# Token-major gates, 64-column products, four more ring places and an opening in half panels, in a hybrid decoder layer on 8 cores

## The chip, the cores and the metric

The kernel runs on one Trainium2 chip, on 8 of its cores at once. The cores do not exchange anything: each writes its own 64 of the 512 tokens and computes what it needs of the others itself. The metric is the device time in microseconds of the slowest core. It is measured over several executions of the program; one more execution is taken with the hardware profiler, and that is the one whose rows are read here.

## The reference

One decoder layer with model width 1024 over 512 tokens, in float32:

```python
x = x + 0.5 * swiglu(rms_norm(x, g1), w_gate, w_up, w_down)              # FFN 1, inner width 2816
h = rms_norm(x, mix_norm)
z, xbc, dt, q, k, v, q_idx, k_idx, w_idx, g_ssm, g_att = split(h @ w_in)
y_ssm = mamba2_branch(z, xbc, dt, ...)    # conv4 over time, chunked scan, y * silu(z), group RMSNorm
y_att = dsa_branch(q, k, v, q_idx, k_idx, w_idx)
merged = sigmoid(g_ssm) * (y_ssm @ w_branch_ssm) + sigmoid(g_att) * (y_att @ w_branch_attn)
x = x + merged @ w_out
x = x + 0.5 * swiglu(rms_norm(x, g2), ...)                               # FFN 2
out = rms_norm(x, final_norm)
```

`dsa_branch` scores all keys with 8 small indexer heads, keeps the 128 best causal keys of each query and does grouped attention on them (16 heads of 64, 4 key/value heads, a distance penalty with a slope per head). `mamba2_branch` has 32 heads of 64 in 4 groups, state 128, chunks of 128 tokens.

## The kernel before

**Tokens and weights.** Each core rotates the sequence so that its own 64 tokens (OWN) end a causal window of T = 512. What later tokens need of earlier ones (FFN 1, the key, value, B and x parts of `w_in`) is computed for the whole window on every core; all else for the own 64 alone. Weights come as 240 panels, `P0` to `P239`, each 128 x 1024 float32 or 512 KB (some a little less), in the order in which the steps use them. The SP queue issues all of them (L543) into a ring of raw slots: `RAW_SLOTS` says how many slots there are from the start and which are added once a step has freed some other buffer. A load waits for the panel that was in its slot before, for that panel's matmuls (`panel_done`) or, where the panel is split, for the split (`lo_done`).

**Two ways to multiply.** *Window* steps (up1, down1, key, B, x; `window`, L1308 to L1310) multiply by 512 columns in three fast passes: aH·wH, aL·wH and aH·wL, where H and L are the high and the low part of a float32. ScalarE (ACT) makes wH of a panel (L688), VectorE (DVE) wL = raw − wH (L942), up to AHEAD = 5 panels ahead and in a ring of 4 places. *Own* steps (`own`, L1332) hold the activations of 64 tokens as the stationary side, once for each half of 64 output rows, and move the raw panel past them: 8 products of 256 columns for a panel. Their results are token-major (token on the partition), so a *turn* follows: ACT copies the bank to `tm` (L736, for own steps times the row's norm factor), TensorE transposes `tm` by two products with the identity (L1425), and ACT or DVE takes the result, as a rule with a function: sigmoid for the gates (`gT`, L829), silu for z (`zs`), a scaling for q (into `qbd`, block-diagonal with zeros).

**Stages, in the table of steps `MIXER_ON` and in `STEPS`.** Opening: x arrives in four quarters (`xT`), `up1.0` starts on each block of x as ACT (aH, L759) and DVE (aL, L1057) have split it. The FFN 1 to about 389 us. The mixer to about 650 us: window steps x.0 to x.15 and B, C with small steps in between. The names used in the text: `logit.k` (L1484) is two heads' logits, `ptr.k` (L1489) the transpose of their probabilities, which ACT copies to `pT` (L891); `pv.k` (L1495) the product with the values, copied to `oS`; `y.g` (L1474, L1475) the scan's output of a group; `gss` and `csq` sums over partitions by a product with ones. The tail: ssm (with yS), att, out, up2 and down2, own steps throughout, and the final norm.

**What sets the order.** Each engine runs the one table `STEPS` in its order and its own list within a step; ACT and DVE do the splits of the panel AHEAD steps on ahead of the step's own work. `HOLD` names the steps ahead of which the splits are held back. Eight PSUM banks go round; a step waits in `enter` until the bank's last reader is done. All engines are in order: an instruction that waits holds up what is behind it.

## Time and profile before

| quantity | value |
|---|---|
| median of 3 runs | 770.91 us (770.62 to 771.76) |
| the profiled execution | 771.06 us |
| its span, slowest core (core 6) | 769.3 us |
| spans of cores 0 to 7 | 764.6, 768.8, 764.5, 768.6, 767.5, 766.9, 769.3, 764.9 us |
| granted TensorE clock of the cores | 0.992 to 0.999 |
| busy, share of the span | PE 742.0 us (96%), DVE 344.5 (45%), ACT 268.0 (35%), POOL 112.2 (15%) |
| HBM read | 126.64 MB, mean 165 GB/s |
| products L1308, L1309, L1310 with aH, aL | 536 of each, 217.9, 213.6 and 213.4 us |
| own products L1332 with raw and aS | 704, 84.4 us |

The span is the time between the first and the last instruction of a core; the execution's own time has about 1.8 us around it. An engine's busy time adds up what its instructions took, while the chain of waits follows the work back from the end. "Idle before <-X" in brackets is how long an engine stood still ahead of a row and what released it. The granted clock of TensorE is given as a share of full speed. In a table by windows "(x52)" is the count of instructions in that stretch. In a row of a timeline several like instructions are put together ("x32"); the start is that of the first. A product in plain float32 shows as two records.

### The profile page before, as it was taken

The page shows a single profiled execution, that of the slowest core. Times are in us where ns is not written, and L with a number is a line of the kernel's source. Part 1 is how long each engine was busy: PE and PEld are TensorE (multiplying, and loading weights), DVE is VectorE, ACT ScalarE, POOL GpSimd, SP SyncE. Part 2 cuts the span into 40 slices and gives each one's busy share as a digit, 9 for nine tenths or more (in the row PEclk, how much of TensorE's full clock was granted, in tenths as well). Part 3 has the DMA queues.
Part 4 walks back from the last instruction along what each step waited for, and adds up shares of the span by engine and source line. Part 5 has one row for each costly group of instructions (what it writes and reads, how often), then busy time and mean ns, then how long its engine had stood idle before and what let it go on. Part 6 is the DMA issues. An engine that isn't in the chain of part 4 may idle for free.

```text
span 769.3 us, 9782 instructions; the slowest of 8 cores (764.5 to 769.3 us)
## 1 busy us (share of the span) xinstructions
PE 742.0 (96%) x3902; PEld 562.1 (73%) x3902; DVE 344.5 (45%) x488; ACT 268.0 (35%) x384; POOL 112.2 (15%) x134
## 2 busy tenths in 40 slices
PE   7999999999999999999999999999999999999866
PEld 6788888888888888888887677777677866556433
DVE  3743333433333333343345778978676455220001
ACT  4732322232232222232231355356756454121002
POOL 4121222122222200000033003031021012000000
PEclk9899999999999999999999999999999999999999
DMA  8333222322322233222256273744535698999995
GB/s 233 129 110 110 85 90 99 110 83 82 110 83 82 96 100 99 97 83 95 98 192 219 66 238 118 244 159 161 192 136 192 207 317 279 315 343 318 342 324 197
DMA packets 35806, 127.56 MB, mean 166 GB/s; under 512 B 4192, under 2 KB 4512, under 8 KB 35760
## 3 DMA queue, kind: packets, MB, share of 16 engines
q1 hardware_dynamic: 35424, 126.80, 49.4%
q8 instruction: 32, 0.52, 0.3%
q0 software_dynamic: 192, 0.11, 0.2%
q14 instruction: 14, 0.11, 0.1%
q10 hardware_dynamic: 144, 0.02, 0.0%
HBM read 126.64 MB, written 0.26 MB: 165 GB/s over the span
## 4 chain that ended last, share of the span: by engine, by line
PE 87%; DMA 9%; DVE 2%; ACT 1%; issue 0%; SPq 0%; DVEq 0%; ACTq 0%
PE bank L1308 22%; PE bank L1309 21%; PE bank L1310 21%; PE bank L1332 11%; DMA raw<-w 7%; DMA xT<-xT_in 2%; PE bank L1466 1%; PE bank L1495 1%; PE bank L1400 1%; PE bank L1448 1%; PE bank L1425 1%; PE bank L1321 1%; PE bank L1484 1%; PE bank L1443 1%; PE bank L1322 1%; PE bank L1323 1%
## 5 line engine op out<-in xcount | busy, mean ns | idle before, releaser
L1308 PE MATMUL bank<-aH,wH 128*128 128x512 f32 x536 | 217.9, 406 | 4.0 <-DVE aL L1057 4.0
L1309 PE MATMUL bank<-aL,wH 128*128 128x512 f32 x536 | 213.6, 399 | 0.0
L1310 PE MATMUL bank<-aH,wL 128*128 128x512 f32 x536 | 213.4, 398 | 0.0
L942 DVE TENSOR_TENSOR wL<-raw,wH 128x1024 fp32r<-128x1024 f32 (+3 forms) x94 | 119.6, 1277 | 171.0 <-ACT wH L688 170.2
L1308 PEld LDWEIGHTS bank<-aH,wH 128*128 128x128 f32 x536 | 101.6, 190 | 33.3 <-DVE aL L1057 5.1
L1309 PEld LDWEIGHTS bank<-aL,wH 128*128 128x128 f32 x536 | 101.7, 190 | 24.9 <-issue 1.4
L1310 PEld LDWEIGHTS bank<-aH,wL 128*128 128x128 f32 x536 | 101.6, 190 | 24.8
L688 ACT ACTIVATE wH<-raw 128x1024 fp32r<-128x1024 f32 (+3 forms) x94 | 95.7, 1024 | 59.2 <-PE bank L1310 53.1
L1332 PE MATMUL bank<-raw,aS 128*64 128x256 f32 x704 | 84.4, 383 | 7.4 <-DMA raw<-w 7.0
L1332 PEld LDWEIGHTS bank<-raw,aS 128*64 128x64 f32 x704 | 49.0, 136 | 37.3 <-issue 18.0
L1309 PE MATMUL bank<-hL,wH 128*128 128x512 f32 x176 | 69.8, 396 | 0.0
L1308 PE MATMUL bank<-hH,wH 128*128 128x512 f32 x176 | 69.8, 396 | 0.0
L1310 PE MATMUL bank<-hH,wL 128*128 128x512 f32 x176 | 69.8, 396 | 0.0
L603 POOL TENSOR_TENSOR hid<-gate_a,up_s 128x512 f32<-128x512 f32 x22 | 28.4, 1291 | 184.7 <-DVE up_s L948 160.1
L746 ACT ACTIVATE hH<-hid 128x512 fp32r<-128x512 f32 x22 | 13.9, 632 | 113.0 <-POOL hid L603 113.0
L1308 PEld LDWEIGHTS bank<-hH,wH 128*128 128x128 f32 x176 | 33.1, 188 | 8.1
L1310 PEld LDWEIGHTS bank<-hH,wL 128*128 128x128 f32 x176 | 33.1, 188 | 8.1
L1309 PEld LDWEIGHTS bank<-hL,wH 128*128 128x128 f32 x176 | 33.1, 188 | 8.1
L977 DVE SCALAR_TENSOR_TENSOR yc<-xp,convc,yc 128x512 f32<-128x512 f32 x40 | 32.9, 823 | 4.8 <-ACT yc L849 4.1
L1268 DVE TENSOR_TENSOR hS<-bank,gsil 128x128 f32<-128x128 f32 x11 | 3.2, 292 | 68.9 <-ACT gsil L918 68.9
L849 ACT ACTIVATE yc<-xp,convc 128x512 f32<-128x512 f32 x20 | 16.3, 814 | 49.9 <-DVE xp L948 49.9
L742 ACT ACTIVATE gate_a<-gate_s 128x512 f32<-128x512 f32 x22 | 13.9, 632 | 56.5 <-DVE gate_s L948 56.5
(239 smaller groups left out, 731.6 us busy)
## 6 DMA issues: line engine op xcount, KB each, us to landing
raw<-w SPq DMA_DIRECT2D x221, 512.0 KB, 7.2
raw<-w SPq DMA_DIRECT2D x16, 448.0 KB, 3.1
xT<-xT_in SPq DMA_DIRECT2D x4, 512.0 KB, 11.2
raw<-w SPq DMA_DIRECT2D x2, 444.0 KB, 3.1
...
```

The costliest lines, as they stand in the source:

```text
L603: gp.tensor_tensor(hid[:], gate_a[:], up_s[:], ALU.mult).then_inc(hid_done, 1)
L688: A(wH[SPLIT_OF[p]][:, 0:WIDTH[p]], raw[SLOT_OF[p]][:, 0:WIDTH[p]], ACT.Copy).then_inc(hi_done, 1)
L742: A(gate_a[:], gate_s[:], ACT.Silu).then_inc(silu_done, 1)
L746: A(hH[:, f], hid[:], ACT.Copy).then_inc(hhi_done, 1)
L849: A(yc[n % 3][:], xp[n % 2][:, 3:], ACT.Identity, bias=convc[:, blk, 4:5], scale=convc[:, blk, 3:4])\
L942: V.tensor_tensor(wL[SPLIT_OF[p]][:, 0:WIDTH[p]], raw[SLOT_OF[p]][:, 0:WIDTH[p]], wH[SPLIT_OF[p]][:, 0:WIDTH[p]].bitcast(F32), ALU.subtrac ...
L977: chain.link(STT(y, xp[n % 2][:, k:k + T], convc[:, blk, k:k + 1], y, ALU.mult, ALU.add))
L1308: mm(out, h, rh(b), start=first and b == 0, stop=False)
L1309: mm(out, h, rl_(b), start=False, stop=False)
L1310: ins = mm(out, l, rh(b), start=False, stop=last and b == blocks - 1)
L1321: mm(out, h, wH[SPLIT_OF[p]][:, cols], start=kk == 0, stop=False)
L1332: ins = mm(out[half * OWN:half * OWN + OWN, 0:UNIT // 2], acts[:, 2 * k + b], cols[:, b, :, half], start=k == 0 and b == 0, stop=k == k_la ...
```

## The change

1. **Opening.** The SP queue issues x's first quarter, the first halves of panels 0 and 1, x's second quarter, the second halves, x's last two quarters, panel 2 and so on. TensorE runs up1.0 and up1.1 block by block together (6 products as each block of x is split), and sum.0 comes after up1.2. The six loads of constants on the POOL queue move from the start to step up1.8.
2. **Slots.** The ring of splits has three places in the mixer (`MIX_SPLITS = 3`), and the two buffers of the fourth become raw slots ("spare"); "mixer" gives 8 slots in place of 6, "queries" (the place of `qbd`) and one "pair" go. In all 39 places in place of 38, and 14 in place of 10 through the first part of the mixer.
3. **Gates.** The sigmoid of an own gate product is taken from its bank token-major, by ACT, into `gT`; the steps turn.ga0 to turn.gs1, aturn and the copies to `tm` for them go. DVE multiplies the token-major att and ssm results by it and adds them; only the sum is transposed (sturn) and copied to `mS` by ACT. In up2 silu and the product with the gate are taken from the bank too, and uturn is one transpose in place of two.
4. **Small products on half arrays.** A logit step is a product with 64 rows of contraction (`qS` in place of `qbd`); `y` and `pv` are made in pairs of products that write 64 partitions each. pv has four steps in place of two, and the ring `pT` two places in place of four, so ACT's copy of ptr.b waits for pv.(b//2 − 1). `oS` and y come out of the bank in one instruction in place of two.

The slopes (`nslope`) follow the new pairing of heads. The core of the diff:

```diff
-SPLITS, AHEAD = 4, 5
+SPLITS, MIX_SPLITS, AHEAD = 4, 3, 5
-RAW_SLOTS = [(4, None, None), (6, ("down1", 3 * KD - 1), "mixer"), (1, ("logit", PAIRS - 1), "queries"),
-             (5, ("pv", 1), "attention"), (1, ("att", KD // 2 - 1, 1), "own"), (8, ("x", XB - 1), "window"),
-             (2, ("x", XB - 4), "pair"), (2, ("x", XB - 3), "pair"), (2, ("x", XB - 2), "pair"), (2, ("x", XB - 1), "pair"),
+RAW_SLOTS = [(4, None, None), (8, ("down1", 3 * KD - 1), "mixer"), (2, ("down1", 3 * KD - 1), "spare"), 
+             (5, ("pv", PAIRS // 2 - 1), "attention"), (1, ("att", KD // 2 - 1, 1), "own"), (8, ("x", XB - 1), "window"),
+             (2, ("x", XB - 3), "pair"), (2, ("x", XB - 2), "pair"), (2, ("x", XB - 1), "pair"),
...
-x.8 turn.ga1 state.1 btr.2 ptr.3
-x.9 own.z3.0 own.z3.1 own.z3.2 own.z3.3 ptr.2 y.1 logit.4 logit.5 csq.2
-x.10 cb.2 pv.0 xtr.8 ptr.5 turn.z3 gss.1 ptr.4 own.gs0.0 own.gs0.1 own.gs0.2 own.gs0.3
+x.8 state.1 btr.2 ptr.2
+x.9 own.z3.0 own.z3.1 own.z3.2 own.z3.3 pv.0 ptr.3 y.1 logit.4 logit.5 csq.2
+x.10 cb.2 xtr.8 ptr.4 turn.z3 gss.1 pv.1 ptr.5 own.gs0.0 own.gs0.1 own.gs0.2 own.gs0.3
...
-B.3 xtr.10 turn.gs0 ptr.6 ptr.7
-C.3 own.gs1.0 own.gs1.1 own.gs1.2 own.gs1.3 att.0.0 pv.1 xtr.11
+B.3 xtr.10 ptr.6 pv.2 ptr.7
+C.3 own.gs1.0 own.gs1.1 own.gs1.2 own.gs1.3 pv.3 att.0.0 xtr.11
...
-STEPS = [("up1", 0), ("up1", 1), ("sum", 0)] + [("up1", j) for j in range(2, 2 * KF)]
+STEPS = [("up1", 0), ("up1", 1), ("up1", 2), ("sum", 0)] + [("up1", j) for j in range(3, 2 * KF)]
...
+    if _n == MIX_FREE:
+        _slots.remove(SPLITS - 1)
...
             for k in range(4):
                 sp.dma_start(xT[:, 2 * k:2 * k + 2], x[:, 2 * k:2 * k + 2]).then_inc(x_loaded[k], 16)
-                if k == 0:
-                    load(0)
-            for p in range(1, N_PANELS):
+                if k < 2:
+                    for p in range(2):
+                        load_half(p, k, raw_ready[SLOT_OF[p]] if k else head_ready[p])
+            for p in range(2, N_PANELS):
...
+                    if is_gate(step[1]):
+                        wait_product(act, step)
+                        A(gT[:, gate_slot(step[1])], out_of(step)[:, 0:UNIT // 2], ACT.Sigmoid, scale=rstdT[:, CH:CH + 1])\
+                            .then_inc(gates_done, 1)
...
-                    if b >= 4:
-                        act.wait_ge(aux_done, AUX[("pv", b // 4 - 1)] + 1)
-                    A(pT[b % 4][:], tiled(out_of(step)[:], P), ACT.Copy).then_inc(pT_done, 1)
+                    if b >= 2:
+                        act.wait_ge(aux_done, AUX[("pv", b // 2 - 1)] + 1)
+                    A(pT[b % 2][:], tiled(out_of(step)[:], P), ACT.Copy).then_inc(pT_done, 1)
...
+                elif kind == "ssm" and step[1] == XB // 2 - 1:
+                    c = step[2]
                     wait_product(dve, step)
-                    V.tensor_tensor(mS[:, 4 * c:4 * c + 4], tiled(out_of(step)[:, 0:4 * OWN]),
-                                    gT[:, 4 * c:4 * c + 4], ALU.mult).then_inc(sg_done, 1)
+                    dve.wait_ge(gates_done, gate_count(f"gs{c}"))
+                    V.tensor_tensor(gT[:, 2 + c], out_of(step)[:, 0:UNIT // 2], gT[:, 2 + c], ALU.mult).then_inc(sg_done, 1)
...
+                if step == ("up1", 0):
+
+                    enter(("up1", 1))
+                    for b in range(KD):
+                        pe.wait_ge(alo_done, b + 1)
+                        for p in range(2):
...
+                            h, l, to = wH[p][:, b * P:(b + 1) * P], wL[p][:, b * P:(b + 1) * P], out_of(("up1", p))[:]
+                            mm(to, h, aH[:, b], start=b == 0, stop=False)
+                            mm(to, h, aL[:, b], start=False, stop=False)
+                            ins = mm(to, l, aH[:, b], start=False, stop=b == KD - 1)
...
                     for j in range(4):
-                        cols = slice(j * P, (j + 1) * P)
-                        mm(out[:, cols], xw[:, CH - 1, cols], flat(M[:, 2 * j:2 * j + 2]), start=True, stop=False)
-                        ins = mm(out[:, cols], prev[:, cols], flat(CTs[:, 2 * j:2 * j + 2]), start=False, stop=True)
+                        to = [out[half * HD:half * HD + HD, j * OWN:(j + 1) * OWN] for half in range(2)]
+                        head = [slice(j * P + half * HD, j * P + half * HD + HD) for half in range(2)]
+                        for half in range(2):
+                            mm(to[half], xw[:, CH - 1, head[half]], M[:, 2 * j + half], start=True, stop=False)
+                        for half in range(2):
+                            ins = mm(to[half], prev[:, head[half]], CTs[:, 2 * j + half], start=False, stop=True)
...
-                    mm(out[:], flat(qbd[:, k]), kT[c][:], start=True, stop=True).then_inc(aux_done, 1)
+                    mm(out[:], flat(qS[h:h + HD, b:b + 2]), kT[c][h:h + HD], start=True, stop=True).then_inc(aux_done, 1)
...
-                    pe.wait_ge(pT_done, 4 * k + 4)
-                    for b in range(4):
-                        for c in range(CH):
-                            ins = mm(out[:, b * P:(b + 1) * P], tokT[:, c, k * P:(k + 1) * P], pT[b][:, c],
+                    pe.wait_ge(pT_done, 2 * k + 2)
+                    for c in range(CH):
+                        for half in range(2):
+                            v = k // 2 * P + half * HD
+                            ins = mm(out[half * HD:half * HD + HD, 0:P], tokT[:, c, v:v + HD], pT[half][:, c],
                                      start=c == 0, stop=c == CH - 1)
```

Two places in the order of instructions. The names: `wH1_54`, `pT0_98` and so on are buffers, the first number being the place in the ring, the second the buffer's own; `bank5` is a PSUM bank.

ACT, in x.8 and x.9 of the mixer, before: from the gate turn.ga1 to the probabilities of logit.5.

```order
L829 ACTIVATE gT_129<-bank4 128x256 [waits aux_done]
L879 ACTIVATE prev_122<-bank5 128x512 [waits aux_done]
L866 ACTIVATE Btok_121<-bank6 128x384 [waits aux_done]
L891 ACTIVATE pT3_102<-bank7 128x512 [waits aux_done]
L688 ACTIVATE wH3_56<-raw5_157 128x1024 [waits panel_done,raw_ready5]
L700 ACT_TABLE_LOAD
L700 ACTIVATE yc2_117<-yc2_117 128x512 [waits conv_done]
L849 ACTIVATE yc0_115<-xp0_113,convc_70 128x512 [waits xsk_done,aux_done,xp_ready]
L736 ACTIVATE tm0_123<-bank2,rstdT_81 128x256 [waits aux_done,panel_done,rstdT_ready]
L891 ACTIVATE pT2_101<-bank4 128x512 [waits aux_done]
```

The same place after, from the state's copy to the copy of ptr.3:

```order
L913 ACTIVATE prev_120<-bank7 128x512 [waits aux_done]
L900 ACTIVATE Btok_119<-bank4 128x384 [waits aux_done]
L925 ACTIVATE pT0_98<-bank5 128x512 [waits aux_done]
L716 ACTIVATE wH1_54<-raw13_163 128x1024 [waits panel_done,raw_ready13]
L728 ACTIVATE yc2_115<-yc2_115 128x512 [waits conv_done]
L883 ACTIVATE yc0_113<-xp0_111,convc_70 128x512 [waits xsk_done,aux_done,xp_ready]
L764 ACTIVATE tm0_121<-bank2,rstdT_81 128x256 [waits aux_done,panel_done,rstdT_ready]
L929 ACTIVATE oS_110<-bank6 128x128 [waits aux_done]
L925 ACTIVATE pT1_99<-bank7 128x512 [waits aux_done]
```

The copy of ptr.2 (`pT2_101`, now `pT0_98`) has moved from behind the `tm` copy to ahead of the split of x.10 (`wH`), and the copy for pv.0 (`oS_110`) has come into the row.

TensorE, behind own.z3 (the last rows of `aS`), before, to the first product of x.10:

```order
L1332 MATMUL bank2<-raw4_156,aS_111 64x256 x3
L1489 MATMUL bank4<-ident_65,negpen_107 128x128 [waits norm_done,turn_out]
L1489 MATMUL bank4<-ident_65,negpen_107 128x128 x3
L1474 MATMUL bank5<-M_144,xw_119 128x128 [waits prev_done,M_done]
...
L1475 MATMUL bank5<-CTs_148,prev_122 128x128
L1484 MATMUL bank6<-kT1_104,qbd_127 128x512 [waits key_ready,turn_out,btok_done]
L1484 MATMUL bank7<-kT1_104,qbd_127 128x512 [waits key_ready,turn_out,pT_done]
L1458 MATMUL bank4<-au_143,ones_67 128x512 [waits au_done,pT_done]
L1308 MATMUL bank0<-aH_89,wH3_56 128x512 [waits lo_done,xp_ready]
```

And after; L1560 is pv.0, L1552 ptr.3, L1534 and L1536 y.1, L1547 logit.4 and logit.5, L1516 csq.2, L1340 the first product of x.10:

```order
L1364 MATMUL bank2<-raw12_162,aS_109 64x256 x3
L1560 MATMUL bank6<-pT0_98,tokT_105 64x128 [waits pT_done,logit_done]
L1560 MATMUL bank6<-pT1_99,tokT_105 64x128
...
L1560 MATMUL bank6<-pT1_99,tokT_105 64x128
L1552 MATMUL bank7<-ident_65,rms_64 128x128 [waits norm_done,prev_done]
L1552 MATMUL bank7<-ident_65,rms_64 128x128 x3
L1534 MATMUL bank4<-M_142,xw_117 64x64 [waits prev_done,M_done,btok_done]
L1534 MATMUL bank4<-M_142,xw_117 64x64
L1536 MATMUL bank4<-CTs_146,prev_120 64x64 x2
...
L1547 MATMUL bank5<-kT1_101,qS_106 128x512 [waits key_ready,turn_out,pT_done]
L1547 MATMUL bank6<-kT1_101,qS_106 128x512 [waits key_ready,turn_out,o_done]
L1516 MATMUL bank7<-au_141,ones_67 128x512 [waits au_done,pT_done]
L1340 MATMUL bank0<-aH_88,wH1_54 128x512 [waits lo_done,xp_ready]
```

pv.0 has come in right behind own.z3, y.1's products are 64 wide, and logit.5 waits for `o_done`, which ACT's copy for pv.0 gives.

The SP queue, at the last slots of the mixer, before (panels 167 to 172):

```order
L543 DMA raw20_172<-w 128x1024 [waits panel_done]
L543 DMA raw21_173<-w 128x1024 [waits panel_done]
L543 DMA raw5_157<-w 128x1024 [waits lo_done]
L543 DMA raw6_158<-w 128x1024 [waits panel_done]
L543 DMA raw7_159<-w 128x1024 [waits panel_done]
L543 DMA raw22_174<-w 128x1024 [waits window_used]
```

And after, panels 168 to 173:

```order
L565 DMA raw21_171<-w 128x1024 [waits panel_done]
L565 DMA raw22_172<-w 128x1024 [waits panel_done]
L565 DMA raw6_156<-w 128x1024 [waits lo_done]
L565 DMA raw7_157<-w 128x1024 [waits panel_done]
L565 DMA raw8_158<-w 128x1024 [waits panel_done]
L565 DMA raw23_173<-w 128x1024 [waits window_used]
```

The load with `[waits lo_done]` in the middle and the two that follow it stand one panel later in the new order: before they are panels 169 to 171, after 170 to 172.

## Rows read from the trace of the kernel before

**Rows 1.** The page's chain by engine

```profile
PE 87%; DMA 9%; DVE 2%; ACT 1%; issue 0%; SPq 0%; DVEq 0%; ACTq 0%
```

**Rows 2.** The cores, span and mean granted clock

```profile
core 1: 768.8 us, clock 0.996
...
core 6: 769.3 us, clock 0.992
```

**Rows 3.** The chain of waits at the end: start, length, what

```profile
742.57 18.11 DMA raw<-w
```

**Rows 4.** Windows of core 6: engines' busy time, clock, DMA share, GB/s

```profile
16.50:23.30 6.80, 6.22 (x15) 4.82 (x16) 5.59 (x7) 5.51 (x9) 0.00 (x0) 0.50 0.56 217
...
398.80:402.20 3.40, 3.34 (x13) 3.34 (x14) 3.40 (x3) 1.70 (x3) 3.23 (x3) 0.50 0.68 276
...
650.80:760.70 109.90, 96.23 (x764) 56.62 (x764) 12.89 (x30) 15.12 (x36) 1.34 (x2) 1.00 0.99 328
```

**Rows 5.** The SP queue's timeline in the mixer's last stretch

```profile
645.78 0.33 SPq L543 DMA_DIRECT2D raw<-w  x1
...
647.38 0.81 SPq L543 DMA_DIRECT2D raw<-w  x2
```

**Rows 6.** ACT's timeline in the opening

```profile
15.52 1.33 ACT L759 ACTIVATE aH<-xT,gains 128x512 fp32r<-128x512 f32 x2 [3.36 <-DMA xT<-xT_in]
17.94 1.33 ACT L759 ACTIVATE aH<-xT,gains 128x512 fp32r<-128x512 f32 x2 [1.08 <-DMA xT<-xT_in]
```

**Rows 7.** PE's timeline in the opening

```profile
9.78 0.48 PE L1308 MATMUL bank<-aH,wH 128*128 128x512 f32 x1
...
17.08 0.80 PE L1308 MATMUL bank<-aH,wH 128*128 128x512 f32 x1 [3.04 <-DVE aL L1057]
...
28.42 1.02 PE L1353 MATMUL bank<-sqacc,ones 128*128 128x512 f32 x2
```

**Rows 8.** PE's timeline in the opening of core 1

```profile
28.03 1.10 PE L1353 MATMUL bank<-sqacc,ones 128*128 128x512 f32 x2 [0.88 <-DVE sqacc L1065]
```

**Rows 9.** PE's timeline: single places of the mixer

```profile
398.86 0.61 PE L1321 MATMUL bank<-wH,aH 128*128 128x296 f32 x1 [1.14 <-DVE tokT L1117]
...
508.20 0.39 PE L1474 MATMUL bank<-M,xw 128*128 128x128 f32 x2
...
509.99 1.02 PE L1458 MATMUL bank<-au,ones 128*128 128x512 f32 x2
...
515.99 0.40 PE L1309 MATMUL bank<-aL,wH 128*128 128x512 f32 x1
...
516.23 0.39 PE L1310 MATMUL bank<-aH,wL 128*128 128x512 f32 x1
...
516.55 3.67 PE L1332 MATMUL bank<-raw,aS 128*64 128x256 f32 x32
...
537.28 1.90 PE L1400 MATMUL bank<-aS,raw 128*128 128x67 f32 x16
```

**Rows 10.** The chain of waits in the mixer

```profile
560.67 3.60 PE bank L1332 x32
...
566.65 1.72 PE bank L1484 x4
...
568.37 0.86 PE bank L1458 x2
...
575.00 3.63 PE bank L1495 x32
```

**Rows 11.** ACT's timeline in the mixer

```profile
555.51 0.62 ACT L891 ACTIVATE pT<-bank 128x512 f32<-128x512 f32 x1
555.99 1.08 ACT L688 ACTIVATE wH<-raw 128x1024 fp32r<-128x1024 f32 x1
```

**Rows 12.** DVE's timeline in the mixer

```profile
557.10 1.23 DVE L942 TENSOR_TENSOR wL<-raw,wH 128x1024 fp32r<-128x1024 f32 x1 [4.88 <-ACT wH L688]
558.24 1.53 DVE L977 SCALAR_TENSOR_TENSOR yc<-xp,convc,yc 128x512 f32<-128x512 f32 x2
```

214 lines of the change are left out of this document (120 added, 94 removed).

## The prediction, made before the changed kernel had run

> **What bounds the kernel now.** I read four views, in this order. First the page's chain by engine [rows 1]: 87% of the way to the end is TensorE (PE), 9% is DMA. So there are two regimes, and an edit is worth something only on the one that rules where it stands. Second the cores [rows 2]: core 6 ends last, at 769.3 us, core 1 at 768.8, and the time is that of the slowest core. Third the end of the chain of waits [rows 3]: its last long piece is a transfer of weights, 742.57 to 760.68, where the last panel is there, and 769.3 − 760.7 = 8.6 us later (turn, norm, output) all is over. Fourth a table by windows [rows 4]: between 650.8 and 760.7 the DMA share is 0.99 at 328 GB/s. A panel is 0.524 MB, so one takes 0.524 / 0.328 = 1.60 us, and TensorE's 96 us of work in these 110 us only follows. Hence: **up to about 645 us a microsecond taken from TensorE's row is a microsecond of the end, if it brings the start of that last stream forward; behind it only the start of the stream and the number of panels in it count.** The stream starts with the issue of panel 170 (out.2.0) at 645.78, with the next two from 647.38 [rows 5]. Both wait for slots that own steps of x.15's stretch release, which is TensorE's progress.
>
> **Tail edits, at 0.** The transposes of up2 (one in place of two), the gates of the two branches applied token-major on DVE, sturn and mS all lie behind 650 us. TensorE has 13.7 us of slack there (109.9 − 96.23) and DVE is busy for 12.9 of 109.9 us [rows 4]. If a branch's gate came late for out.0, the raw slots ahead of it would be full and the stream would pause; it would have to be over 1.6 us late for one panel. I take 0, bounds −0.5 to +1.
>
> **Slots.** The ring of the mixer gets 10 to 14 places and the whole 38 to 39. In the tail panel 170 now goes into a slot that x.15's split gives back, and panel 171 is the one behind the att.3.0 release (before, 170 was). So the same event restarts the stream one panel further on: −1.6, one panel's time [rows 4]. Bounds: 0 if the earlier issue only waits for the same work, −2.0 if the slot is free well before. I take −1.6.
>
> **Opening.** Before, TensorE starts block 0 at 9.78, waits 3.04 us for the third quarter of x (ACT's aH starts at 15.52 on its landing, the fourth at 17.94) [rows 6], and up1.1 ends at 28.42 [rows 7]. In between the granted clock is 0.50 for 6.8 us [rows 4]. After, two panels are opened in halves and each block of x that arrives gives 6 matmuls in place of 3, so less work is left when x's last quarter lands. 48 matmuls at 0.24 us start to start (515.99 to 516.23 [rows 9]) are 11.5 us. If x never held them up they would end at 9.8 + 11.5 = 21.3. The other bound: x's last quarter stands one transfer later in the queue (1.6 us), so its last aL is ready near 17.94 + 2.2 + 1.6 = 21.7, of which block 6 is 0.7 earlier, and 12 matmuls then take 2.9: 23.9, or 25.0 where the clock is still at the half for half of it. Against it: the constants' loads no longer share the time before 14 us, and what x gains there I can't read from a row. I take 23.4, so −5.0 (bounds −7.0 to −3.4). Core 1, second in span, reaches the same place at 28.0 [rows 8], 0.4 before core 6, and should gain much the same, so the slowest core gains what core 6 gains, less some tenths that I don't price.
>
> **The mixer.** This is where the change can lose. The ring of transposed probabilities pT shrinks from 4 places to 2. In TensorE's new order own.z3 is followed by pv.0; in ACT's, the copy of ptr.2 stands ahead of the split of x.10 and now waits until pv.0 has read that place. Before, the copy that stood there (ptr.3's) ran at 555.51 and the split at 555.99 [rows 11]. own.z3 ends at 560.67 + 3.60 = 564.27 [rows 10]. pv.0 was 32 records in 3.63 us, 0.113 each; now it is 16, in pairs on the two column halves. If halves run beside each other that is 0.9, if not 1.8. I take 0.9: a panel of an own step is done that way, 32 records of 256 columns in 3.60 us, 0.1125 each, no longer than the 0.119 of L1400's 16 records of 67 columns in 1.90 us [rows 9]. So pv.0 ends at 565.2.
> Behind it on ACT and DVE, in this order: pT 0.5, wH 1.1 [rows 11], DVE's wL 1.2, three taps of the convolution 2.3 (1.53 for two) [rows 12], ACT's silu 0.6, a tap 0.8, tm 0.4, oS 0.3: 565.2 + 7.2, and 0.1 for the hand-overs, is 572.5. logit.5 waits for o_done (oS). TensorE comes to it at 568.4: 564.3 + 0.9 (pv.0) + 0.6 (ptr.3) + 1.8 (y.1, as y.0 from 508.20 to 509.99 [rows 9]) + 0.86 (logit.4, half of 1.72 [rows 10]); now the same place is 566.65 + 1.72 = 568.37 with two logits done, and x.10 starts 0.86 behind it. That is a **wait of 4.1 us which is not there now**, and with pv.0 moved ahead x.10 starts 4.1 + 0.9 = 5.0 later.
> What comes off behind it: pv.0 as it was, −3.6; pv.1 of 3.8, for which pv.1 to pv.3 come at 0.9 each, −1.1; four gate turns of two 128x128 records at 0.11, −0.9; logits 6 and 7, which stand together on the two row halves, between 0 and −0.86, −0.6. The 64-wide y has twice the records at half the time: 0, bounds 0 to +1.7 for each of four, y.1 in the shadow of the wait. So far: 5.0 − 3.6 − 1.1 − 0.9 − 0.6 = −1.2.
> Changes of operand shape: from L1310 to L1332 the start moves by 0.32 where within a pass it moves by 0.24 (the rows at 515.99, 516.23 and 516.55 [rows 9]), 0.08 to 0.09 each; some 14 more of them make +1.2. The Trainium skill ("TensorEngine Tiling (Array Packing)", Key Properties) says that changing the tiling mode drains TensorE, while tiles of one mode can load weights and multiply in parallel. The first speaks against this change; the row agrees with it at that small price, and the second is what the 0.9 for pv stands or falls with.
> The clock: after a gap of 1.14 us ahead of the row at 398.86 [rows 9] it is at 0.50, that is 1.2 GHz, for 3.4 us [rows 4]; that costs 1.7. A gap of 3.04 in the opening is followed by 6.8 us, 3.4 lost, but there TensorE had been idle on and off before. A 4.1 us gap in full work is nearer to the first: +1.7, bounds 0 to 3.4. A second wait of the same kind (ptr.4 on pv.1, ptr.5 ahead of gs0) I work out at 1.2; at the half clock TensorE comes that much later, so it is inside the 1.7.
> Mixer: −1.2 + 1.2 + 1.7 = **+1.7**, bounds −4 (stall hidden, no clock fall) to +8 (no halves in parallel, both waits in full).
>
> **Sum.** The profiled execution took 771.06, its span 769.3; the median is 770.91, 0.15 below, so no correction. 771.06 − 5.0 − 1.6 + 1.7 = **766.2 us**. A move of 0.2% or 1.5 us is about what a measurement of this kernel can tell from none.
>
> **Rivals.**
> A, the forecast with its bounds: 762 to 769.4. Chance 0.60. A part of it is that the slots don't move the stream: 767.8.
> B, the wait at logit.5 is hidden or short and the opening runs without a half clock: opening −6.0, mixer −1.2 + 1.2 − 4.1 = −4.1, slots −1.6: 759.4. For it: the row of ACT is worked out, and DVE had waited 4.88 us for ACT's split there already [rows 12], so some of its work may be done earlier. Against it: pv.0 has to follow z3, and 7.2 us of work stand in one row behind it. Chance 0.14.
> C, no change to be seen: the opening gives its lower bound of 3.4, the clock fall costs 3.4, slots nothing; the mixer is then −1.2 + 1.2 + 3.4 = +3.4: 771.1, or 769.5 with the slots. Chance 0.13.
> D, slower: records on column halves load and run one after another, each at the price of a full one (0.113 [rows 10]; L1400's 67 columns already cost 0.119 [rows 9], so a record may have a floor). pv is then 4 × 0.9 dearer, and each y 1.8 (32 records at 0.11 for 16), of which y.1 lies in the wait and y.3 in the tail: +3.6 + 3.6 = +7.2; the sum is 766.2 + 7.2 = 773.4. It decides from 0.09 us a packed record upward, where three fifths of the 7.2 come, 4.3, and little of the 4.9 gained is left. For it: no row of before shows a record of 64 columns moved at this shape. Against it: own panels. Chance 0.13.
>
> **How the numbers follow.** Faster: A and B, 0.74. Same: C, 0.13. Slower: D, 0.13. The range runs from 760.0 (part of B out) to 771.5 (D out), 8 in 10. The likeliest case's own is 762 to 769.4.
>
> **What would show it.** Opening: the first L1353 record follows up1.2, so look for the end of the 48 matmuls, near 23.4, and a wait under 1.5 us inside. Stream: panel 170's issue before att.3.0's end, DMA share 0.99 from a place about 4.8 us earlier, last landing near 756, still 8.6 us to the end. Mixer: a wait of TensorE of 3 to 5 us ahead of logit.5 put down to ACT oS, and the granted clock at 0.5 behind it; ACT's pT copy of ptr.2 waiting some 10 us for pv.0. pv at 0.9 each and y at 1.8; 1.8 and 3.6 mean D. Were ACT's pT copy not to wait, or the stream to start elsewhere than behind att.3.0, my sum would be wrong in its largest terms.

## The result and the profile after

In its first session the changed kernel took **777.1 us** (median of 4 executions, 776.56 to 777.98), the kernel before 771.34 beside it: a ratio of 1.0074, interval 1.0056 to 1.0092. It is 0.7% slower where I had forecast 766.2. The number can only be read beside the clocks of all cores: in all four executions cores 6 and 7 ran with a mean granted clock near 0.955, while the other six never did. Whatever the kernel, some executions on record have a pair of cores (mostly 0 and 1, or 2 and 3) or a whole die (cores 0 to 3 or 4 to 7) at a lower clock and take 3 to 82 us longer, so a time called **undisturbed** below is the median of the executions in which no core's mean clock was under 0.975.

The cores in the profile (as in [rows 2]):

```profile
core 1: 762.2 us, clock 0.994
...
core 5: 765.5 us, clock 0.991
core 6: 774.8 us, clock 0.952
core 7: 772.5 us, clock 0.955
```

Of the other six, five end sooner than in the kernel before (core 1 at 762.2 in place of 768.8; core 2 has 764.6 where it had 764.5), and the slowest of them, core 5, ends at 765.5. Cores 6 and 7 end 9 and 7 us behind it. Where they lose it stands in the page of core 6, in the row of the granted clock (tenths, 40 slices), and in its chain [rows 1]:

```profile
PEclk9999999999999999999999999999978888888899
...
PE 91%; DMA 4%; DVE 3%; ACT 1%; issue 1%; SPq 0%; DVEq 0%; ACTq 0%
```

The table by windows (each line a stretch from:to and its length; then, as in [rows 4], busy times and counts of PE, PEld, which is TensorE's loading of weights, DVE, ACT and POOL, then clock, DMA share, GB/s) for core 6:

```profile
10.00:24.00 14.00, 13.88 (x61) 10.93 (x60) 10.55 (x15) 11.09 (x18) 0.00 (x0) 1.00 0.79 257
24.00:390.00 366.00, 366.00 (x1582) 294.89 (x1580) 138.16 (x141) 104.51 (x131) 60.50 (x52) 1.00 0.30 101
563.10:570.00 6.90, 4.96 (x7) 2.23 (x8) 5.88 (x10) 4.50 (x9) 0.73 (x1) 0.51 0.25 97
570.00:574.50 4.50, 4.50 (x20) 3.64 (x20) 3.55 (x6) 3.90 (x8) 3.24 (x3) 1.00 0.00 0
574.50:735.00 160.50, 155.51 (x996) 101.12 (x996) 55.02 (x94) 48.59 (x73) 10.96 (x15) 0.81 0.82 263
```

The same for core 5:

```profile
564.60:571.50 6.90, 5.33 (x8) 2.50 (x9) 5.88 (x10) 4.51 (x9) 0.96 (x2) 0.51 0.09 37
574.50:735.00 160.50, 148.92 (x1116) 97.39 (x1114) 56.02 (x99) 49.45 (x76) 10.81 (x16) 1.00 0.86 284
```

Both cores go to 0.50 for 6.8 us at 563 to 565. On core 5 the clock then stays at 1.00. On core 6 it is at 1.00 for 4.5 us and then at **0.81 for 160.5 us**, a level that no row of before had shown; it does 996 matmuls there while core 5 does 1116. The 0.50 begins inside a wait that I had foreseen and goes on behind it. TensorE on core 6:

```profile
556.82 1.04 PE L1560 MATMUL bank<-pT,tokT 128*64 128x128 f32 x16
557.80 0.66 PE L1552 MATMUL bank<-ident,rms 128*128 128x128 f32 x4
558.38 0.34 PE L1534 MATMUL bank<-M,xw 128*64 128x64 f32 x4
...
559.46 1.12 PE L1547 MATMUL bank<-kT,qS 64*128 64x512 f32 x2
565.04 2.07 PE L1547 MATMUL bank<-kT,qS 64*128 64x512 f32 x2 [4.45 <-ACT oS L929]
567.04 2.08 PE L1516 MATMUL bank<-au,ones 128*128 128x512 f32 x2
568.13 1.42 PE L1340 MATMUL bank<-aH,wH 128*128 128x512 f32 x1
569.34 0.63 PE L1341 MATMUL bank<-aL,wH 128*128 128x512 f32 x1
```

pv.0 (L1560) begins at 556.82 and ptr.3 at 557.80, so its 16 records take 0.98 us; y.1 begins at 558.38 and logit.4 at 559.46, so y takes 1.08 where it took 1.79 [rows 9]. Then TensorE stands still for **4.45 us** until ACT's oS (L929). Behind it logit.5, csq.2 and the first product of x.10 take 4.3 us together (565.04 to 569.34), where the old prices, half of 1.72, 0.86 [rows 10] and 0.24, make 2.0: a little over twice as long, at half the clock. The 0.50 runs from 563.1 to 570.0, so 1.9 of its 6.8 us lie in the wait, where TensorE has nothing to lose, and 4.9 us in work. ACT's and DVE's rows show why:

```profile
557.97 0.60 ACT L925 ACTIVATE pT<-bank 128x512 f32<-128x512 f32 x1 [9.94 <-PE bank L1560]
558.47 1.05 ACT L716 ACTIVATE wH<-raw 128x1024 fp32r<-128x1024 f32 x1
563.04 0.63 ACT L728 ACTIVATE yc<-yc 128x512 f32<-128x512 f32 x1 [3.53 <-DVE yc L1008]
563.64 0.81 ACT L883 ACTIVATE yc<-xp,convc 128x512 f32<-128x512 f32 x1
564.36 0.45 ACT L764 ACTIVATE tm<-bank,rstdT 128x256 f32<-128x256 f32 x1
564.72 0.26 ACT L929 ACTIVATE oS<-bank 128x128 f32<-128x128 f32 x1
```

```profile
559.55 1.22 DVE L972 TENSOR_TENSOR wL<-raw,wH 128x1024 fp32r<-128x1024 f32 x1 [14.38 <-ACT wH L716]
560.69 1.53 DVE L1007 SCALAR_TENSOR_TENSOR yc<-xp,convc,yc 128x512 f32<-128x512 f32 x2
```

The copy of ptr.2 (L925) waited 9.94 us for pv.0, and the split, the taps, silu and tm stand in one row behind it, as worked out. The opening on core 6 has no half clock and no wait but some 0.3 us ahead of the fifth block: the 48 matmuls run from 10.04 to 21.75, where up1.2 starts. I had put that at 23.4:

```profile
10.04 0.48 PE L1391 MATMUL bank<-aH,wH 128*128 128x512 f32 x1
```

```profile
21.75 0.39 PE L1340 MATMUL bank<-aH,wH 128*128 128x512 f32 x1
```

The stream of the tail on core 1 (SP queue; before, panel 170 left at 645.78 on core 6 [rows 5], and at 644.00 on core 1): panels 168 to 170 leave at 632.52, panel 171 at 640.25.

```profile
632.52 1.27 SPq L565 DMA_DIRECT2D raw<-w  x3
```

```profile
640.25 0.33 SPq L565 DMA_DIRECT2D raw<-w  x1
```

At the end the last piece of transfer runs to 746.68 + 19.32 = 766.00 on core 6 [rows 3], and 8.8 us later all is over, as before.

```profile
746.68 19.32 DMA raw<-w
```

### The profile page after: what moved, and what is told of

The parts are those of the page before. It is cut to its first block, busy times and chain, and to the rows that moved or that the text cites. A ratio compares the mean times of both kernels' runs of the same rounds, so it can differ in the third digit from the quotient of the medians.

```text
span 774.8 us, 9848 instructions; the slowest of 8 cores (762.2 to 774.8 us)
## 1 busy us (share of the span) xinstructions
PE 754.0 (97%) x3943; PEld 564.3 (73%) x3943; DVE 345.4 (45%) x497; ACT 259.2 (33%) x366; POOL 109.8 (14%) x133
## 4 chain that ended last, share of the span: by engine, by line
PE 91%; DMA 4%; DVE 3%; ACT 1%; issue 1%; SPq 0%; DVEq 0%; ACTq 0%
PE bank L1340 21%; PE bank L1341 21%; PE bank L1342 21%; PE bank L1364 16%; DMA raw<-w 2%; PE bank L1524 2%; DMA xT<-xT_in 1%; PE bank L1448 1%; PE bank L1506 1%; PE bank L1547 1%; PE bank L1516 1%; PE bank L1353 1%; PE bank L1354 1%; PE bank L1501 1%; PE bank L1355 1%
## 5 line engine op out<-in xcount | busy, mean ns | idle before, releaser
L1340 PE MATMUL bank<-aH,wH 128*128 128x512 f32 x520 | 212.3, 408 | 0.0
L1341 PE MATMUL bank<-aL,wH 128*128 128x512 f32 x520 | 208.1, 400 | 0.0
L1342 PE MATMUL bank<-aH,wL 128*128 128x512 f32 x520 | 208.0, 400 | 0.0
L972 DVE TENSOR_TENSOR wL<-raw,wH 128x1024 fp32r<-128x1024 f32 (+3 forms) x92 | 116.0, 1266 | 181.1 <-ACT wH L716 180.4
L1340 PEld LDWEIGHTS bank<-aH,wH 128*128 128x128 f32 x520 | 99.6, 192 | 28.4 <-issue 5.5
L1341 PEld LDWEIGHTS bank<-aL,wH 128*128 128x128 f32 x520 | 99.6, 192 | 24.3 <-issue 1.5
L1342 PEld LDWEIGHTS bank<-aH,wL 128*128 128x128 f32 x520 | 99.5, 191 | 23.8
L716 ACT ACTIVATE wH<-raw 128x1024 fp32r<-128x1024 f32 (+3 forms) x92 | 93.6, 1023 | 64.1 <-PE bank L1342 58.2
L1364 PE MATMUL bank<-raw,aS 128*64 128x256 f32 x704 | 89.7, 406 | 2.3 <-DMA raw<-w 1.9
L1364 PEld LDWEIGHTS bank<-raw,aS 128*64 128x64 f32 x704 | 51.4, 145 | 33.5 <-issue 7.5
L1340 PE MATMUL bank<-hH,wH 128*128 128x512 f32 x176 | 69.8, 396 | 0.0
L1340 PEld LDWEIGHTS bank<-hH,wH 128*128 128x128 f32 x176 | 33.2, 188 | 8.1
L978 DVE TENSOR_TENSOR up_s<-bank,rstd 128x512 f32<-128x512 f32 x22 | 15.2, 690 | 37.9 <-PE bank L1342 37.9
```

The source lines that it names most:

```text
L716: A(wH[SPLIT_OF[p]][:, 0:WIDTH[p]], raw[SLOT_OF[p]][:, 0:WIDTH[p]], ACT.Copy).then_inc(hi_done, 1)
L972: V.tensor_tensor(wL[SPLIT_OF[p]][:, 0:WIDTH[p]], raw[SLOT_OF[p]][:, 0:WIDTH[p]], wH[SPLIT_OF[p]][:, 0:WIDTH[p]].bitcast(F32), ALU.subtrac ...
L978: return V.tensor_tensor(dst, out_of(step)[:, 0:cols.stop - cols.start], rstd[:, cols], ALU.mult)
L1340: mm(out, h, rh(b), start=first and b == 0, stop=False)
L1341: mm(out, h, rl_(b), start=False, stop=False)
L1342: ins = mm(out, l, rh(b), start=False, stop=last and b == blocks - 1)
```

## The experiments

What the first session showed has a name below, the **6/7 stretch**: cores 6 and 7 at a mean clock near 0.955 while cores 4 and 5 beside them are untouched. Where it comes alone the time is 8 to 11 us longer, once 13.5. The kernel before, timed beside each batch on four chips, is at 773.0 undisturbed (60 of 92 executions), and has the 6/7 stretch in **0 of 92**.

### The wait taken away; the wait put into the kernel before; the opening alone; the slots

Theory W: the wait ahead of logit.5 brings the 0.50 and the 0.81. Theory P: the denser work does.

```diff
 e1_no_wait, against the changed kernel
-x.8 state.1 btr.2 ptr.2
-x.9 own.z3.0 own.z3.1 own.z3.2 own.z3.3 pv.0 ptr.3 y.1 logit.4 logit.5 csq.2
-x.10 cb.2 xtr.8 ptr.4 turn.z3 gss.1 pv.1 ptr.5 own.gs0.0 own.gs0.1 own.gs0.2 own.gs0.3
+x.8 state.1 btr.2 pv.0 ptr.2
+x.9 own.z3.0 own.z3.1 own.z3.2 own.z3.3 ptr.3 y.1 logit.4 logit.5 csq.2
+x.10 cb.2 pv.1 xtr.8 ptr.4 turn.z3 gss.1 ptr.5 own.gs0.0 own.gs0.1 own.gs0.2 own.gs0.3
```

> The changed kernel, with pv.0 moved ahead of ptr.2 (into x.8) and pv.1 ahead of ptr.4, so that ACT's copies of the probabilities find their place in pT free. All work is kept. Theory W (the 4.45 us wait of TensorE ahead of logit.5 is what brings the granted clock to 0.50 on all cores for 6.8 us, and 5 us later to 0.81 for 160 us on cores 6 and 7): no wait over 1 us there, no stretch at 0.81 on any core, every core's mean clock at 0.985 or more, and a time of 757 to 763 us (core 5's 765.5 span less up to 7.9 us, plus 1.8; the DMA stream may keep a part). Theory P (the denser small products on half arrays, or the whole kernel's higher rate of work, bring the 0.81): the wait is gone, but cores 6 and 7 still have a stretch of over 100 us at 0.81, and the time stays above 770.

Measured: 762.51, ratio 0.9876 (0.9846 to 0.9906); undisturbed 762.35. TensorE comes to logit.5 without a wait, no core shows 0.50 behind it, and the 6/7 stretch did not come in four executions.

```diff
 e2_wait_in_before, against the kernel before
+                    if b == 3:
+                        act.wait_ge(panel_done, PANEL[("own", "z3", 3)] + 1)
...
+                    if k == 5:
+                        pe.wait_ge(tm_done, turned(product(("own", "z3", 3))) + 1)
```

> The kernel before, all its products and slots as they were, with two waits added: ACT's copy of ptr.3 waits for the end of own.z3, and TensorE waits ahead of logit.5 for the tm copy of z3, which stands behind that copy, the split of x.10, silu and a tap. Theory W: TensorE stands still 4 to 5 us ahead of logit.5 on every core, the clock is 0.50 for 3.4 to 6.8 us behind it, and cores 6 and 7 go to 0.81 for about 160 us: 778 on the other cores, 785 to 792 for the slowest. Theory P: the wait and the 0.50 as well, but no 0.81 anywhere, and 777 to 780.

Measured: 779.42, ratio 1.0086 (1.0066 to 1.0106); undisturbed 779.3, that is +6.3. TensorE's row on the slowest core (core 2), and its windows:

```profile
571.42 1.22 PE L1488 MATMUL bank<-kT,qbd 128*128 128x512 f32 x1 [4.26 <-ACT pT L893]
```

```profile
569.30:576.00 6.70, 4.58 (x7) 2.33 (x8) 5.63 (x10) 4.11 (x7) 0.73 (x1) 0.60 0.09 38
576.00:700.00 124.00, 119.89 (x792) 84.89 (x792) 56.08 (x92) 53.50 (x83) 15.27 (x18) 0.99 0.78 257
```

The wait is 4.26 us, and the 0.50 follows on all cores (3.4 us on two of them, 6.8 on six; on this core it runs from 570.6 to 577.4, so each window holds a part of it). But there is no 6/7 stretch. By its letter that is Theory P, by e1 it is Theory W: neither holds alone.

```diff
 e3_opening_only, against the kernel before: the hunks of the opening (SP order, halves, pairing, STEPS, constants at up1.8)
```

> The kernel before with the new opening alone: halves of panels 0 and 1, up1.0 and up1.1 block by block, sum.0 behind up1.2, the constants' loads at up1.8. Both theories: no clock at 0.81; the first product of the ki panel (behind sum.1) 6.0 to 6.6 us earlier than before on cores 1 and 6, and the whole 6 us faster: 764 to 766.5, if the gain is all the opening's own.

Measured: 768.16, ratio 0.994 (0.9916 to 0.9964); undisturbed 768.0: **−5.0**, what the sum had for the opening, and 1 us short of what this expectation hoped for: the last core reaches sum.1 at 392.15 (before 395.69), and core by core the gain there is 2.5 to 5.6 us. (These starts are counted from each core's own first instruction, as all times of a profile here are.)

```diff
 e4_old_slots, against e1_no_wait
-SPLITS, MIX_SPLITS, AHEAD = 4, 3, 5
+SPLITS, MIX_SPLITS, AHEAD = 4, 4, 5
-RAW_SLOTS = [(4, None, None), (8, ("down1", 3 * KD - 1), "mixer"), (2, ("down1", 3 * KD - 1), "spare"),
+RAW_SLOTS = [(4, None, None), (7, ("down1", 3 * KD - 1), "mixer"),
...
-             (2, ("x", XB - 3), "pair"), (2, ("x", XB - 2), "pair"), (2, ("x", XB - 1), "pair"),
+             (2, ("x", XB - 4), "pair"), (2, ("x", XB - 3), "pair"), (2, ("x", XB - 2), "pair"), (2, ("x", XB - 1), "pair"),
...
-    if _n == MIX_FREE:
-        _slots.remove(SPLITS - 1)
```

> e1 with the ring of raw slots nearly as in the kernel before: 4 split places throughout, no spare slots, 7 mixer slots (38 in all), so that out.2.0 (panel 170) waits for att.3.0 again. Against e1: 1.6 us slower if one panel's place in the stream is what the slots are worth, up to 3 slower if more places also let the stream run fuller from 600 us on, 0 if they don't matter. Theory W also says that this kernel has no stretch at 0.81, Theory P that it has.

Measured: 763.93, undisturbed 763.93 against 762.35: **+1.6**, one panel; the seven undisturbed executions here and the three of e1 do not overlap (763.05 to 764.46, 761.53 to 762.67). On core 5 the release by att.3.0 lets panel 170 go at 634.49 here and panel 171 at 634.31 in e1.

Theory W also said that no core of this kernel would be at 0.81, and that missed. The profile is of an execution of 771.16 us in which cores 0 and 1 are at 0.81 from 578 to 737 us, with no wait of TensorE over 1.0 us in the 30 us ahead of it; e5's profile has the same on the same two cores. Core 0:

```profile
578.10:736.90 158.80, 154.57 (x994) 99.32 (x994) 49.17 (x88) 41.29 (x63) 8.84 (x12) 0.81 0.89 288
```

So a stretch of some 160 us at 0.81 is no mark of the wait by itself. What is left to ask is what brings it to cores 6 and 7.

### The changed kernel again, the first wait alone, the wide y, the constants alone

> The changed kernel unaltered, timed again beside the others. So far cores 6 and 7 were at 0.81 for 160 us in each of its 4 executions, while the kernel before with a wait at the same place showed no such stretch in a profile with the same 0.50. Theory C (the 0.81 stretch comes to a pair of cores from time to time in any of these kernels, and not from this change): most of the executions here have all cores at 0.985 or more, and the undisturbed ones take 4 to 5 us less than the kernel before beside them: about 768 to 769 where that is at 773. Theory K (something in this kernel brings the 0.81): a pair of cores has a mean clock near 0.955 in nearly every execution, and the time is 4 to 7 us above the kernel before.

Measured: 777.01 (13 executions, 768.15 to 800.78), ratio 0.998 (0.9944 to 1.0017); **undisturbed 769.1**. Five executions are undisturbed and two have the 6/7 stretch, which is neither Theory C's "most" nor Theory K's "nearly every". Undisturbed it is 4 us under the kernel before.

```diff
 e6_first_wait_gone, against the changed kernel
-x.8 state.1 btr.2 ptr.2
-x.9 own.z3.0 own.z3.1 own.z3.2 own.z3.3 pv.0 ptr.3 y.1 logit.4 logit.5 csq.2
+x.8 state.1 btr.2 pv.0 ptr.2
+x.9 own.z3.0 own.z3.1 own.z3.2 own.z3.3 ptr.3 y.1 logit.4 logit.5 csq.2
```

> The changed kernel with pv.0 alone moved ahead of ptr.2; pv.1 stays behind ptr.4 and gss.1. It tells what the second wait of that kind is worth. If it costs TensorE its 0.76 us (the profile of the changed kernel) and no clock: 0.5 to 1 us slower than with both moved (762.5), 763.3. If it grows once the first wait no longer delays everything: 1.2 to 2.5 us slower. If it hides: equal.

Measured: 767.65 in 4 executions, two of them undisturbed, at 760.44 and 761.07; ratio 0.9838 (0.9815 to 0.9861). So leaving pv.1 where it was is 1.6 us better than moving it, where the expectation had it equal or worse. The second wait is not hidden: it stands in TensorE's row at 0.76 us, as in the changed kernel. This is the fastest version. TensorE and ACT of its slowest core (core 4):

```profile
555.74 3.67 PE L1364 MATMUL bank<-raw,aS 128*64 128x256 f32 x32
...
561.02 1.13 PE L1547 MATMUL bank<-kT,qS 64*128 64x512 f32 x4
562.08 1.12 PE L1516 MATMUL bank<-au,ones 128*128 128x512 f32 x2
...
572.30 0.66 PE L1552 MATMUL bank<-ident,rms 128*128 128x128 f32 x4 [0.76 <-ACT pT L925]
```

```profile
550.24 0.60 ACT L925 ACTIVATE pT<-bank 128x512 f32<-128x512 f32 x1 [0.30 <-PE bank L1552]
550.74 1.05 ACT L716 ACTIVATE wH<-raw 128x1024 fp32r<-128x1024 f32 x1
```

The copy of ptr.2 now waits 0.30 us, the split of x.10 stands at 550.74, and logit.4 and logit.5 are four records in 1.06 us (561.02 to 562.08) on the two row halves, at once, where two logits took 1.72 [rows 10]. In the changed kernel the wait stands between these two, so they can't overlap.

```diff
 e5_wide_y, against e1_no_wait: y's products and VectorE's two instructions as in the kernel before
-                            mm(to[half], xw[:, CH - 1, head[half]], M[:, 2 * j + half], start=True, stop=False)
+                        mm(out[:, cols], xw[:, CH - 1, cols], flat(M[:, 2 * j:2 * j + 2]), start=True, stop=False)
```

> e1 (no wait) with the scan's output y as in the kernel before: 128-wide products, 16 records in place of 32, and the two instructions of VectorE. The profile shows y at 0.93 us now and 1.79 before. If TensorE's row sets the end for y.0, y.1 and y.2, and y.3 lies in the tail: 3 x 0.86 = 2.6 us slower than e1, at 765.1; if part of it is covered by ACT and DVE, 0.9 to 1.7; my prediction had this at 0.

Measured: 764.21, undisturbed 763.66 against 762.35: **+1.3**, the middle of the three, from three executions each on two chips. In the kernel with the wait, y on the full array made no difference that shows (e11 below, 769.3 against 769.2).

```diff
 e7_late_constants, against the kernel before: the six loads on the POOL queue from the start to ("up1", KD)
```

> The kernel before with its six loads of constants moved from the start to step up1.8 and nothing else. It tells how much of the opening's 5.0 us is theirs. If the constants' many small packets kept x's quarters back: x's third quarter lands 2 to 4 us sooner, TensorE's wait of 3 to 4 us in the opening shrinks, and the whole is 2 to 4 us faster. If the order of the loads and the pairing of two panels do it all: within 0.5 us of the kernel before.

Measured: 786.37; none of the six executions is undisturbed, so it gave no time of its own. Timed again (e7b, below) it gave 770.37 undisturbed, five of five, ratio 0.9966 (0.9953 to 0.998): **−2.6**.

### How often, and the constants with the new order

> The changed kernel once more. So far a pair of cores was at 0.81 for 160 us in 12 of its 17 executions, and in 9 of 33 of the kernel before. Theory C (chance, the same for every kernel): here about as often as in the kernel before beside it. Theory K2 (any kernel can meet it, but a kernel that stands still in full work and starts again meets it more often): in at least two thirds of the executions, and as often in the kernel before with the added wait. The undisturbed executions take 768 to 770 either way.

> The kernel before with the two added waits, again (a wait of 4.3 us ahead of logit.5, clock at 0.50 behind it for 3.4 to 6.8 us). Undisturbed 779 to 780. Theory C: a pair at 0.81 about as often as in the kernel before beside it. Theory K2: in at least two thirds of the executions, as in the changed kernel.

> The changed kernel with pv.0 ahead of ptr.2 and nothing else, the fastest so far, again. Undisturbed 760 to 762. Theory C: a pair at 0.81 as often as in the others. Theory K2: no oftener than in the kernel before, since the long wait is gone.

Measured: the changed kernel 786.5, ratio 0.9997 (0.996 to 1.0034), undisturbed 769.6 (4 of 13; the 6/7 stretch in 2); the kernel before with the wait 780.14, undisturbed 779.9 (4 of 6; the 6/7 stretch in none); e6b 778.64, undisturbed 760.38 (3 of 7; the 6/7 stretch in none), ratio 0.9838 (0.9817 to 0.9858). The two thirds that Theory K2 asks of the kernel before with the wait did not come.

```diff
 e8_constants_at_start, against e6: the loads of the constants where the kernel before has them
```

> The same with the six loads of constants back at the start, the new order of the opening kept. In the kernel before, moving these loads alone brought sum.1 on the slowest core from 395.7 to 393.8. If they are worth the same here: x's later quarters land 1 to 2 us later, sum.1 on the slowest core at 391.5 to 393 in place of 390 to 391, and the whole is 1 to 2 us slower than the kernel without that, at 762 to 763. If the new order alone hides them: equal within 0.5.

Measured: 784.36, one execution of six undisturbed, 764.98: +4.5 on e6, more than expected, but from one execution. The same edit to the changed kernel (e12 below, five undisturbed executions) costs 3.5. The start of sum.1 (L1353 of the kernel before, behind 380 us), the earliest and the latest core of each profile:

| kernel | sum.1, first core | last core |
|---|---|---|
| before | 392.70 | 395.69 |
| constants late, old order (e7) | 391.91 | 393.77 |
| new order, constants at the start (e8) | 390.20 | 395.34 |
| both (changed kernel) | 388.69 | 390.14 |

In these profiles, one for each kernel, the late constants alone bring the last core 1.9 us, the new order alone 0.4, the two together 5.6. In e8 the second halves of the panels stand ahead of x's third quarter while the constants still load: on core 5 ACT waits for them and for x, TensorE stands still for 4.65 us and the clock is 0.50 for 6.8 us:

```profile
16.83 0.63 ACT L792 ACTIVATE wH<-raw 128x512 fp32r<-128x512 f32 x1 [3.08 <-DMA raw<-w]
18.17 2.00 ACT L785 ACTIVATE aH<-xT,gains 128x512 fp32r<-128x512 f32 x3 [0.71 <-DMA xT<-xT_in]
```

```profile
19.73 0.80 PE L1389 MATMUL bank<-aH,wH 128*128 128x512 f32 x1 [4.65 <-DVE aL L1085]
```

### The share of the 6/7 stretch

> The changed kernel, for the share of its executions in which a pair of cores is at 0.81 (so far 21 of 30, the kernel before 15 of 50). Theory own (the share is the kernel's own): 8 or more of 13 again, and 5 or fewer of 17 in the kernel before beside it. Theory chance: within two or three executions of the share of the kernel before. Undisturbed: 768 to 770 either way.

> The changed kernel with pv.0 ahead of ptr.2, for the same share (so far 6 of 11). Theory own, with the long wait as its cause: a third or fewer. Theory own, with the rest of the change as its cause: two thirds. Theory chance: like the kernel before. Undisturbed 760 to 761.3.

> The kernel before with the constants' loads at up1.8 alone (so far 6 of 6). Theory own: nearly all again. Theory chance: like the kernel before. If there are undisturbed executions, their time tells what the move is worth by itself: the slowest core reached sum.1 1.9 us sooner with it, so 771 to 771.5 where the kernel before is at 773.

Measured on one chip: the changed kernel 778.82, ratio 1.0044 (1.0013 to 1.0076), one of 13 undisturbed at 768.2, seven with the 6/7 stretch; e6c 760.39, four of four undisturbed, ratio **0.9838 (0.9823 to 0.9853)**; the kernel before beside them, 15 of 17 undisturbed. For the changed kernel that is Theory own, with the long wait as its cause. For e7b it is not: Theory own had said that nearly all of its executions would have a low pair, as six of six did before, and none of five did. So the share of low clocks of every sort says little about a kernel; only cores 6 and 7 are counted below. What else it takes was tried with three more kernels:

```diff
 e10_opening_and_wait: e3 with the two added waits of e2
 e11_changed_wide_y: the changed kernel with y on the full array, as in e5
 e12_changed_constants_at_start: the changed kernel with the constants' loads as in e8
```

> The kernel before with the new opening and late constants, and the two added waits; no products on half arrays, old slots, old gates. Undisturbed: 768.0 + 6.3 = 774.3. Theory S (in the changed kernel all cores come out of the opening within 1.5 us of each other, stand still together at logit.5 and start again together, and that brings the 0.81): in two thirds or more of the executions. Theory D (it takes the wait and the denser small products behind it): in a third or fewer.

> The changed kernel with its wait, and y on the full array as in the kernel before. Undisturbed: 769.4 + 0.9 to 1.3 = 770.5. Theory S: the 0.81 in two thirds or more of the executions. Theory D, if y is the dense part: in a third or fewer; if pv or the logits are, as often as in the changed kernel.

> The changed kernel with its wait, the constants' loads back at the start; the cores reach sum.1 between 390 and 395.5 in place of 388.7 to 390.1. Undisturbed: 769.4 + 4 = 773.5. Theory S: the 0.81 in a third of the executions or fewer, as the cores no longer start again together. Theory D: in two thirds or more, as all its products are there.

Measured (13, 13 and 12 executions): e10 785.53, undisturbed 774.8, the 6/7 stretch in 4; e11 778.83, undisturbed 769.3, in 8; e12 781.33, undisturbed 772.7, in 6. Ratios 1.0066 (1.0017 to 1.0115), 1.0032 (0.9983 to 1.008), 1.006 (1.0007 to 1.0112). All executions together:

| kernels | executions | 6/7 stretch |
|---|---|---|
| before | 92 | 0 |
| any kernel without the long wait (e1, e3 to e8) | 54 | 0 |
| before with the wait (e2, e9) | 10 | 0 |
| new opening with the wait, old products (e10) | 13 | 4 |
| the changed kernel and its variants with the wait (e11, e12) | 68 | 29 |

**The long wait is needed** for the 6/7 stretch: with it gone, the stretch is gone, in 54 executions. 26 of these ran on the chip where the changed kernel had it in 7 of 13, and 17 of the 26 are of variants of the changed kernel. The wait need not be 4.45 us: in e11, where y takes longer and so the wait is shorter, it is 3.75. The products on half arrays are not needed: e10 has none of them and has the stretch in 4 of 13. Theory D falls by that, though by its letter ("a third or fewer") e10's count is its own. Theory S is not decided. Its two thirds were reached by none of the three, e12 was to bring the cores apart and did not, since all eight reached sum.1 between 393.5 and 395.4, and as each core's times start with its own first instruction, no profile shows whether the cores stand still at the same moment. Why the kernel before with the wait has no such stretch (0 of 10, its cores 3.3 and 4.4 us apart at sum.1) stays open. Ten executions are few: they ran on two chips where the changed kernel had it in 7 and in 2 of 13.

## Why the prediction was wrong

**What held.** On undisturbed executions (769.2, the median of the ten, against 773.0) the change is worth −3.8 us; the sum had −4.9. Point by point:

| term of the sum | predicted | shown |
|---|---|---|
| opening | −5.0 | −5.0 in the whole (e3); −6.7 at its place on core 6 |
| slots | −1.6 | −1.6 (e1 against e4) |
| tail edits | 0 | last panel to the end 8.8 us, before 8.6 |
| mixer without its wait | −4.1 | −6.0, what is left (773.0 − 5.0 − 1.6 = 766.4, e6 at 760.4) |
| the wait at logit.5 | +4.1 | 4.45 in TensorE's row |
| the clock behind it | +1.7 | 2.3 to 2.9 (of 6.8 us at 0.50, 4.5 to 5.9 in work) |
| the wait in the whole | +5.8 | +8.8 (769.2 against e6) |

*The mixer without its wait* was under-rated by y: I put it at 0 with a bound only above, and said that twice the records at half the time is the same in the sum. But y on half arrays takes 1.08 us in place of 1.79, since the halves run beside each other. e5 shows 1.3 us for it in the whole. The other part is logit.4 and logit.5, which take 1.06 us in place of 1.72 once no wait parts them. With pv.0 at 0.98 rival D, records one after another, is out.

*The wait and the clock behind it.* The row of ACT was right to a tenth: 7.2 us of work behind pv.0 were forecast, and from 557.80 to 565.04 it is 7.24. For the clock I had two rows, 3.4 us at 0.50 behind a gap of 1.14 and 6.8 behind one of 3.04, and took the first for "full work". The wait of 4.45 us was followed by the second. On the eight cores the 0.50 begins 0.9 to 2.3 us ahead of the wait's end, so 4.5 to 5.9 us of it fall on work, and half of that is its price: the term was mis-sized by some 0.6 to 1.2 us. The same holds for the 3.4 that the prediction gives for the old opening: that 0.50 begins at 16.50 and the wait ends at 17.08. From own.z2 to own.gs0 the changed kernel takes 46.42 us on core 0 (where the clock has no 0.81), e6 38.77 on core 4:

```profile
531.81 0.65 PE L1364 MATMUL bank<-raw,aS 128*64 128x256 f32 x4
```

```profile
578.23 0.44 PE L1364 MATMUL bank<-raw,aS 128*64 128x256 f32 x2
```

```profile
534.12 0.65 PE L1364 MATMUL bank<-raw,aS 128*64 128x256 f32 x4
```

```profile
572.89 0.44 PE L1364 MATMUL bank<-raw,aS 128*64 128x256 f32 x2
```

The first two are the changed kernel, the last two e6. The difference is 7.7: the wait 4.45, the clock 2.5 (the 0.50 on core 0 runs to 569.0, 5.0 us past the wait's end at 563.98), and 0.7 for the two logits that the wait parts. The second wait, 0.76 us, is in both. Of the 8.8 us in the whole 1.1 lie outside this stretch, and no run took them apart.

*The opening's size* held in the whole, but not the way to it, and that is luck in part. Core 6 gains 6.7 us (28.42 to 21.75), more than the 5.0 that I worked out for it, and the cores do not gain much the same, as I had assumed: at sum.1 the first core gains 4.0, the last 5.6. My reason for it held only in part too: I gave the gain to the pairing of two panels and left the constants' loads as something that no row tells; the table on sum.1 shows that the new order without them brings 0.4 us to the last core.

*The tail edits* at 0 fit the end of the profile, but no run took them out alone.

**What failed** is the step "the time is that of the slowest core" together with the step on the clock. I priced a fall of the clock as some microseconds at 0.50 and counted its end as its whole cost. In the changed kernel the fall is followed by 160 us at 0.81 on cores 6 and 7, some 4 to 6 us later in the three profiles that have it, in 4 of 4 executions of the first session and in 15 of 43 overall. It costs core 6 9.3 us against core 5, and the slowest core is then one of the two. Without it the first session's slowest span would be core 5's 765.5, about 767.3 us with the 1.8 around it, inside the range. The sum had no term for this: none of my rivals held a third level, and the range ended at 771.5. Rival D had the right sign for another reason, and fell. What the runs show in place of the step is that the long wait is needed for that stretch; what else it takes stays open.

The Trainium skill ("TensorE: Matmul & The Clock Gate", Part 1) speaks of a peak-current limiter that takes a whole die to 13/16 of the clock once three of its cores run dense matmuls, and holds it while the load lasts. The level (0.81, neither of the clock's two levels of 1.2 and 2.4 GHz) agrees with this case's traces. The rest differs: all eight cores run at 1.00 with TensorE busy throughout from 24 to 390 us (366.00 of 366.00 us on core 6), a pair can be met and not its die, and the stretch ends after 160 us though the load goes on. Read as a rule it would have put the kernel before at 0.81 from the opening on, which its mean clocks of 0.992 to 0.999 rule out. What I should have taken from it is that a third level exists, so that a price for the clock needs a case for it.

The same skill says ("TensorEngine Tiling (Array Packing)", Key Properties) that different tiles can load weights and multiply in parallel, and that a change of the tiling mode drains TensorE. This case's rows agree with both: pv.0's 16 records take 0.98 us, and the step from full to half arrays shows at about the price I gave it. The transpose ahead of y.1 takes 0.58 us to y.1's start (557.80 to 558.38) where y is on half arrays, and in the kernel before, where nothing changes shape, 0.49:

```profile
564.21 0.66 PE L1489 MATMUL bank<-ident,negpen 128*128 128x128 f32 x4
564.70 0.28 PE L1474 MATMUL bank<-M,xw 128*128 128x128 f32 x1
```
